# Output projection of a decoder block, ordered by column block instead of by token tile

**Profiler page.** One profiled execution on the slowest core, in us unless ns is written; L12 is line 12 of the kernel. 1 busy time (PEld: TensorE's weight loads), 2 busy tenths in 40 slices (PEclk: granted clock), 3 DMA queues, 4 the chain that ended last, 5 costly groups with the idle time before them and its releaser, 6 DMA issues.

```text
span 1203.1 us, 15276 instructions
## 1 busy us (share of the span) xinstructions
PE 1142.0 (95%) x6478; PEld 493.3 (41%) x6478; DVE 269.5 (22%) x754; ACT 176.1 (15%) x387; POOL 32.6 (3%) x43
## 2 busy tenths in 40 slices
PE   9999999999999899999999889889898989898998
PEld 6455555453333334333333333333343333333344
DVE  1474542261112112111111111112111111111122
ACT  1313554041111101000000000001000000000011
POOL 1122100010000000000000000000000000000000
PEclk9999999999999999999999999999999999999999
DMA  8944173979999999999999999999999999999991
GB/s 281 343 141 156 55 210 151 383 264 424 425 430 432 431 428 431 431 431 429 434 433 431 431 431 434 431 429 431 435 430 433 429 435 433 430 431 431 426 390 37
DMA packets 40311, 448.33 MB, mean 373 GB/s; under 512 B 7455, under 2 KB 10624, under 8 KB 26354
## 3 DMA queue, kind: packets, MB, share of 16 engines
q1 hardware_dynamic: 38686, 441.66, 87.8%
q0 software_dynamic: 1264, 5.27, 1.2%
q10 hardware_dynamic: 324, 0.86, 0.3%
HBM read 446.71 MB, written 4.22 MB: 375 GB/s over the span
## 4 chain that ended last, share of the span: by engine, by line
PE 69%; DMA 29%; ACT 1%; issue 0%; DVE 0%; SPq 0%; DVEq 0%
PE ps L443 22%; DMA ring<-in_w_e 16%; PE ps L472 13%; DMA wbuf<-in_w_e 13%; PE ps L1544 7%; PE ps L1632 5%; PE ps L412 4%; PE ps L403 3%; PE ps L1757 2%; PE ps L1668 2%; PE ps L1689 2%; ACT xres L601 1%; PE ps L462 1%; PE ps L1593 1%; PE ps L1623 1%; DMA wbuf<-in_w_in 1%
## 5 line engine op out<-in xcount | busy, mean ns | idle before, releaser
L443 PE MATMUL ps<-ring,xres 128*64 128x512 f32 x1216 | 273.8, 605 | 18.9 <-DMA ring<-in_w_e 18.7
L443 PE MATMUL ps<-wbuf,xres 128*64 128x512 f32 x832 | 187.7, 606 | 11.7 <-DMA wbuf<-in_w_e 11.7
L664 DVE TENSOR_SCALAR oT<-ps 128x512 f32<-128x512 f32 x32 | 22.1, 692 | 681.7 <-PE ps L443 681.7
L443 PEld LDWEIGHTS ps<-ring,xres 128*64 128x64 f32 x1216 | 88.5, 139 | 192.7 <-issue 161.6
L472 PE MATMUL ps<-ring,xres 128*64 128x512 f32 x608 | 134.8, 595 | 12.5 <-ACT xres L601 12.5
L443 PEld LDWEIGHTS ps<-wbuf,xres 128*64 128x64 f32 x832 | 60.1, 140 | 131.7 <-issue 112.0
L472 PE MATMUL ps<-wbuf,xres 128*64 128x512 f32 x384 | 85.0, 595 | 8.1 <-ACT xres L601 8.1
L1544 PE MATMUL ps<-wbuf,hT 128*128 128x512 f32 (+2 forms) x224 | 85.8, 540 | 0.6 <-DMA wbuf<-in_w_in 0.6
L597 ACT ACTIVATE oT<-oT 128x512 f32<-128x512 f32 x30 | 18.9, 631 | 458.9 <-DVE oT L664 458.9
L472 PEld LDWEIGHTS ps<-ring,xres 128*64 128x64 f32 x608 | 42.2, 137 | 91.8 <-issue 80.4
L412 PE MATMUL ps<-xres 64*128 64x512 f32 x256 | 63.6, 615 | 0.0
(11 more groups left out here) (250 smaller groups left out, 751.2 us busy)
## 6 DMA issues: line engine op xcount, KB each, us to landing
ring<-in_w_e SPq DMA_DIRECT2D x51, 4096.0 KB, 37.7
wbuf<-in_w_e SPq DMA_DIRECT2D x33, 4096.0 KB, 38.9
ring<-in_w_e SPq DMA_DIRECT2D x14, 2048.0 KB, 19.1
wbuf<-in_w_e SPq DMA_DIRECT2D x10, 2048.0 KB, 12.1
wbuf<-in_w_in SPq DMA_DIRECT2D x9, 2048.0 KB, 12.6
wbuf<-in_w_out SPq DMA_DIRECT2D x2, 2048.0 KB, 8.4
ring<-in_w_ple_gate SPq DMA_DIRECT2D x2, 2048.0 KB, 42.6
rel_rows_repeated<-rel_rows POOLq DMA_DIRECT2D x1, 3072.0 KB, 18.2
```

The costliest lines, as they stand in the source:

```text
L443: l = mm((G, Lb)[n // 2][(n % 2) * SLOTS:(n % 2 + 1) * SLOTS, :], xeT[:, k, :], dealt(slots[at][:, r * 2 * DFF:(r + 1) * 2 * DFF])[n], sta ...
L664: d.tensor_scalar(gc, ps[0][:, :], LIMIT, None, ALU.min).then_inc(s["gc_ready"], 1)
```

**Old kernel.**

| what | before |
|---|---|
| time, median of 3 (range) | 1207.09 us (1206.62 to 1207.33) |
| the profiled execution: time, span | 1205.12 us, 1203.1 us |
| TensorE busy | 1142.0 us, 95% of the span |
| DMA, mean rate over the span | 373 GB/s |
| DMA at 240 to 245, 245 to 250, 250 to 255, 255 to 260 us | 303, 20, 239, 206 GB/s |
| DMA at 260 to 265, 265 to 270, 270 to 275 us | 360, 411, 417 GB/s |
| DMA at 300 to 400, 400 to 800, 800 to 1150 us | 430, 431, 431 GB/s |
| granted TensorE clock, 200 to 800 us | 1.00 |
| a residual add, a sum of squares (VectorE) | 0.69 us, 0.69 to 0.75 us and 0.08 us for its sum |

**Reference program.**

```python
merged = (jax.nn.sigmoid(ga) * (o_a @ w_branch_a[i]) + jax.nn.sigmoid(gb) * (o_b @ w_branch_b[i]))
x = x + merged @ w_out[i]                      # (256, 1024) @ (1024, 1024)
x = x + moe_ffn(rmsnorm(x, g_ffn[i]), w_router[i], b_router[i], w_e1[i], b_e1[i], w_e2[i], b_e2[i])
...
logits = (hf @ w_r + b_r).astype(jnp.float32)  # in moe_ffn: (256, 1024) @ (1024, 32)
top_val, top_idx = lax.top_k(logits, TOP_K)    # 4 of 32 experts
gu = xe @ w1[e] + b1[e]                        # w1[e] (1024, 2048)
return act @ w2[e] + b2[e]                     # w2[e] (1024, 1024)
```

**Patch.** The four products go in the order 0, 2, 1, 3: the left column half for both tiles, then the right. The transposes of x, their copies and the adds follow that order. Piece 6 is loaded after two products instead of three. The first copy of x's transposes waits for three products instead of two, because it writes where the products of tile 0 read. The split of b_e1 stands ahead of these copies on ScalarE, and ahead of the third add on VectorE; tile 0's split of x comes after it.

```diff
--- before.py
+++ after.py
@@ -110,6 +110,7 @@
 assert not LATE
 WBUF = [0, 1, 2, 0, 1, 2, 0, 1, 0, 2, 3]
 NITEM = 16
+WO_ORDER = [0, 2, 1, 3]
 GATED = [(0, 0, 512), (0, 512, 512), (1, 0, 512), (1, 512, 256), (1, 768, 256)]
 
 
@@ -763,7 +764,7 @@
                 sp.wait_ge(pr_ps, 4)
                 load_first(sp, 4)
                 load_first(sp, 5)
-                sp.wait_ge(wo_ps, 3)
+                sp.wait_ge(wo_ps, 2)
                 load_first(sp, 6)
                 sp.wait_ge(wo_ps, 4)
                 load_first(sp, 7)
@@ -1040,10 +1041,10 @@
                     a.copy(hTv[:, k0:k0 + 4, t * P:(t + 1) * P], ps[4 + k % 2][:, :].rearrange("p (k t) -> p k t", k=4)).then_inc(t_ev, 1)
 
                 def x_copy(n):
-                    k = NT + 4 + n
+                    k = NT + 4 + WO_ORDER.index(n)
                     sc.wait_ge(t_ps, k + 1)
                     if n == 0:
-                        sc.wait_ge(wo_ps, 2)
+                        sc.wait_ge(wo_ps, 3)
                     t, k0 = n // 2, 4 * (n % 2)
                     a.copy(xT[t][:, k0:k0 + 4, :], ps[4 + k % 2][:, :].rearrange("p (k t) -> p k t", k=4)).then_inc(t_ev, 1)
 
@@ -1072,13 +1073,13 @@
                     sc.wait_ge(b1_sub, i + 2)
                     a.copy(b1p[rows], b1f[rows]).then_inc(b1_cast, 1)
 
+                b1_part(0, slice(0, 2 * NE))
+                b1_part(1, slice(NE, 2 * NE))
                 x_copy(0)
+                x_copy(2)
                 x_copy(1)
                 hi(0)
-                b1_part(0, slice(0, 2 * NE))
                 mid(0)
-                x_copy(2)
-                b1_part(1, slice(NE, 2 * NE))
                 x_copy(3)
                 hi(1)
                 mid(1)
@@ -1344,13 +1345,13 @@
 
                 def add(i):
                     t, c = i // 2, slice((i % 2) * 512, (i % 2 + 1) * 512)
-                    ve.wait_ge(wo_ps, i + 1)
+                    ve.wait_ge(wo_ps, WO_ORDER.index(i) + 1)
                     d.tensor_tensor(x[:, t, c], ps[(i + 2) % 4][:, :], x[:, t, c], ALU.add).then_inc(x2_ready, 1)
 
                 def square(i):
 
                     t, c = i // 2, slice((i % 2) * 512, (i % 2 + 1) * 512)
-                    ve.wait_ge(x2_ready, i + 1)
+                    ve.wait_ge(x2_ready, WO_ORDER.index(i) + 1)
                     l = d.tensor_tensor_reduce(out=xr[t][:, c], in0=x[:, t, c], in1=x[:, t, c], scale=1.0 / DM,
                                                scalar=EPS if i % 2 == 0 else sm2[:, t, 0:1],
                                                op0=ALU.mult, op1=ALU.add, accum_out=sm2[:, t, 0:1] if i % 2 == 0 else ssx[:, t:t + 1])
@@ -1382,15 +1383,15 @@
 
                 add(0)
                 square(0)
+                add(2)
+                square(2)
+                b1_first()
+                b1_rest(0, slice(0, 2 * NE))
+                b1_rest(1, slice(NE, 2 * NE))
                 add(1)
                 square(1)
-                b1_first()
-                b1_rest(0, slice(0, 2 * NE))
                 remainder(0, 0)
                 remainder(0, 1)
-                add(2)
-                square(2)
-                b1_rest(1, slice(NE, 2 * NE))
                 last_part(0, 0)
                 last_part(0, 1)
                 add(3)
@@ -1691,11 +1692,11 @@
                         l.then_inc(wo_ps, 1)
 
                 def x_rows(n):
-                    te.wait_ge(x2_ready, n + 1)
-                    half_rows(x, n, 4 + n, rows_of)
+                    te.wait_ge(x2_ready, WO_ORDER.index(n) + 1)
+                    half_rows(x, n, 4 + WO_ORDER.index(n), rows_of)
 
                 def router(t, ks):
-                    te.wait_ge(t_ev, NT + 4 + 2 * t + (ks[-1] // 4 + 1))
+                    te.wait_ge(t_ev, NT + 4 + WO_ORDER.index(2 * t + ks[-1] // 4) + 1)
                     for k in ks:
                         l = mm(ps[2 + t][:, 0:NE], xT[t][:, k, :], wr[:, k, :], start=k == 0, stop=k == KT - 1)
                     if ks[-1] == KT - 1:
@@ -1709,17 +1710,19 @@
                 branch(3)
                 merged_rows(2)
                 te.wait_ge(ld_wo[0], 16)
-                w_out(0)
+                w_out(0, range(0, 5))
                 merged_rows(3)
+                w_out(0, range(5, KT))
+                w_out(2, range(0, 3))
+                x_rows(0)
+                w_out(2, range(3, KT))
                 te.wait_ge(ld_wo[1], 16)
-                w_out(1)
-                x_rows(0)
-                w_out(2, range(0, 3))
-                x_rows(1)
-                w_out(2, range(3, KT))
+                w_out(1, range(0, 3))
+                x_rows(2)
+                w_out(1, range(3, KT))
                 te.wait_ge(wr_ready, 1)
                 w_out(3, range(0, 3))
-                x_rows(2)
+                x_rows(1)
                 w_out(3, range(3, 6))
                 router(0, range(4))
                 w_out(3, range(6, KT))
```

**Predicted.** Most of the run was taken as bound by the stream of expert weights, full from slice 9 on. The kernel before plus TensorE's wait, 1207.1 + 2.1, gave 1209.2 us, range 1207.0 to 1210.8.

**After the run.** New time over old: 1.0029, so close to no change.

| | before | changed |
|---|---|---|
| time, median (range, executions) | 1206.39 us (1204.77 to 1208.03, 10) | 1210.62 us (1207.43 to 1212.39, 10) |
| ratio to before | | 1.0029, 95% interval 1.0018 to 1.0039 |
| profiled execution: span | 1203.1 us | 1207.1 us |

The changed kernel is slower by 0.29%, 2.2 to 4.7 us by the interval. The profiled executions differ by 4.0 us in their spans.

The account below looks back on a forecast made before the run.

Parts of the forecast that it names:

- The wait: TensorE at its third transposes of x, reached at 253.26 us, waits about 2.1 us for the first copy, ending at 255.35.
- No slack behind it: Products, router, piece 7, first expert and stream all move by about 2.1 us; transfers run full to the end.
- Piece 6 earlier buys nothing: Piece 6 loads about 7 us earlier for no gain; the stream's gap lies behind piece 6 instead of ahead.
- what a wait costs TensorE: Behind the third transposes of x, everything moves by the wait alone, about 2.1 us.

**Why the prediction was right in its direction and short in its size.**

The prediction said 1209.2 us, 2.1 us above the kernel before, with 0.56 on "within 0.2%". The kernel measured 1210.62 us against 1206.39 us, a ratio of 1.0029. It came out slower, inside the range given (up to 1210.8 us), but by more than 0.2%, the outcome that had been given 0.38. The measured rise, 4.2 us, is twice the forecast one. That the range still held it is in part luck: the forecast started from a median of three executions, 1207.1 us, which was 0.7 us high.

**The main cause.** The change puts the whole split of b_e1 ahead of the copies of x's transposes on ScalarE, and ahead of the third add on VectorE. Its five steps alternate between the two engines, 9.7 us from 244.81 to 254.53. TensorE needs the first of those copies for a free transpose bank. It waited 2.13 us for it, and then ran at half clock for about 3.4 us, which cost another 1.70 us. The fourth product with w_out ended 3.97 us later, piece 7 of the expert weights was issued 3.97 us later, and the last wait for weights ended 4.02 us later. With only the second part of the split moved back behind the copies, and the rest of the change kept, the kernel took 1206.96 us against 1206.26 us, a ratio of 1.0005 (0.9996 to 1.0014). With the split alone moved ahead in the kernel before, it took 1209.77 us.

**The wait: right.** The prediction put the split from 245.0 to 254.7, the copy's end at 255.35 and the wait at about 2.1 us. In the trace they are 244.81, 254.53, 255.14 and 2.13 us. Adding the steps of a chain that hops between two engines from their measured durations was enough.

**No slack behind it: right, but "unchanged" is too simple.** The prediction said that the delay of piece 7 would pass to the end unchanged, since the transfers run full. The delay was 3.97 us at piece 7 and 4.02 us at the last wait for weights, and with 4.29 us of plain added work on TensorE in the same place the kernel took 1210.94 us against 1206.26 us. In the seven traces of the changed kernel and its variants the delay with which the experts began was handed on to within 0.1 us up to 622 us. From 640 us on, where TensorE waits for weights 2.5 us at a time and often falls to half clock behind it, four of the seven lost 2.1 to 3.6 us more by the end; with the split alone moved ahead, 1.83 us at 622 us had become 5.4 us of span.

**Piece 6 earlier buys nothing: right as far as measured.** It was issued 7.4 us earlier and the gap in the stream moved behind it. With its old load time put back in the changed kernel the median was 1209.74 us, with executions from 1207.52 to 1213.01, against 1210.62 us; a value of a microsecond couldn't be told from none.

**The term that failed: what a wait costs TensorE.** The prediction stated that everything behind the wait would "move by that", 2.1 us, counting the wait alone at the clock of before, and so put the clock's part at nothing. The measured delay was 3.97 us. The missing term is the clock: six instructions of the fourth product held the chain for 4.28 us instead of 2.58, with the granted clock at 0.50 from 257 to 259 us. It was seen in both traces of the changed kernel and in the one with piece 6's old load time. With the wait filled by work of its own length, the same instructions started at the same moment and took 2.58 us, and so they did with the split's second part moved back. The trace of the kernel before had this price in it: of nine waits of 2.45 to 2.53 us for expert weights, seven were followed by a half clock that made the next 32 instructions take 8.59 to 8.78 us instead of 7.09. With this term the sum would have been 1206.4 + 2.1 + 1.7 + 0.1 = 1210.3 us.

What remains open is how steady that term is. With the split alone moved ahead in the kernel before, TensorE waited 1.59 us, and the clock stayed at 1.00 behind the wait. With the wait filled, the clock fell at 265 us instead, and the time fell by only 0.6 us against the changed kernel beside it. The mean clocks of the timed executions, 0.9876 and 0.9875 for the changed kernel against 0.9891 and 0.9884 before, give an estimate of 1.8 and 1.1 us more lost to the clock, with standard errors of 0.7 and 0.9 us. So the share of the half clock in the average loss is plausible but not pinned down; that removing the cause of the wait removes the whole loss is shown.

**What to carry to other kernels.**

When work is moved ahead on an engine that also frees buffers for a busier one, add up the whole chain of the moved work across all engines that it alternates between, and compare its end with the moment at which the busy engine needs the buffer. If the busy engine is TensorE at full clock, price a wait of some microseconds above its own length: look in the trace for waits of like length that it already has, and for what the instructions behind them took. Read the clock there in short windows, as an average over hundreds of microseconds hides it. And issuing a transfer earlier is worth nothing while the next transfer of the same stream still waits for an event that hasn't moved.

**What was not expected of the hardware.**

- After TensorE had been busy without a break from 200 to 253 us, a wait of 2.13 us was followed by a stretch at half clock (0.50 from 257 to 259 us, 1.00 again from 260), starting about 1.2 us after it had resumed. In a second trace of the same kernel the wait was 2.76 us, and the clock was down from 256 us, almost as soon as it resumed.
- The length of the wait alone didn't decide it. A wait of 1.59 us had no fall behind it, and in the kernel with the split's second part moved back one of 1.97 us, at 656 us, had. Of nine waits of 2.45 to 2.53 us in the kernel before, seven had one and two had none.
- The clock can also fall with no wait ahead of it. With the wait filled, TensorE was busy from 250 to 268 us, and the granted clock was 0.50 from 265 to 268, over the identity products that follow the router's. With piece 6's old load time the same happened at 267 to 269 us, after TensorE had been busy from 255.43 us on. The kernel before and the one with the split's second part moved back went through the same instructions at 1.00.
